# Two of three modulation groups summed on VectorE instead of TensorE, their weights loaded by GpSimd's queue, with the gate scans and the attention scores reordered

## The diff under test

Groups 2 and 3 are no longer in the trunk's chunks (24 are left, in a ring of five slots). Their weights come transposed, as 32 blocks of 128 rows by 1,024, through two buffers in the sixth slot. GpSimd's queue issues each block once its buffer is free. TensorE spreads each condition vector over all partitions once; VectorE multiplies each block by it, two passes for a block, one for each half of the tokens, with the sum along the row. The blocks are placed by number: 4 ahead of the convolution, 11 in the attention, 9 ahead of merge 8 and 8 ahead of merge 16. The gate scans move behind the first probabilities, and two late blocks instead of one stand ahead of each turn. The router's shift products move behind gate 23.

```diff
-RING = 6
+RING = 5
+MOD_SLOT = RING
+MOD_FIRST, MOD_BLOCKS, MOD_BUFS = 16, 32, 2
+BLOCKS_EARLY, BLOCKS_SCORED, BLOCKS_PROBS, BLOCKS_MERGE = 4, [2, 2, 2, 2], [0, 1, 1, 1], [9, 8]
...
 # SyncE, ahead of the first expert's chunks
+            sp.wait_ge(S["block_used"], MOD_BLOCKS)
+            load_expert(0, 0, MOD_SLOT)
...
 # GpSimd
+            arrived(pool, C_MOD_LAST)
+            for b in range(MOD_BLOCKS):
+                if b >= MOD_BUFS:
+                    pool.wait_ge(S["block_used"], b - MOD_BUFS + 1)
+                pool.dma_start(mod_buf[b % MOD_BUFS], w_mod_t[b]).then_inc(block_in[b % MOD_BUFS], 16)
...
 # VectorE
+            def mod_blocks(n):
+
+                for b in itertools.islice(blocks, n):
+                    dve.wait_ge(block_in[b % MOD_BUFS], 16 * (b // MOD_BUFS + 1))
+                    if b:
+                        dve.wait_ge(S["block_used"], b)
+                    w = mod_buf[b % MOD_BUFS]
+                    for s, product in ((0, unread), (1, w)):
+                        ins = dve.scalar_tensor_tensor(product, w, 1.0, cond_rows[:, s, :], ALU.mult, ALU.mult,
+                                                       accum_out=mod[:, MOD_FIRST + b, s:s + 1])
+                    ins.then_inc(S["block_used"], 1)
...
             for p in range(NH // 2):
                 att_probs(2 * p)
                 att_probs(2 * p + 1)
+                if p == 0:
+                    row_scans()
+                mod_blocks(BLOCKS_PROBS[p])
                 att_turned(2 * p)
                 att_turned(2 * p + 1)
                 if p < NH // 2 - 1:
                     att_scores(2 * p + 2)
                     att_scores(2 * p + 3)
+                mod_blocks(BLOCKS_SCORED[p])
                 att_out(p)
...
-            for u in range(8, 24):
+            mod_blocks(BLOCKS_MERGE[0])
+            for u in range(8, 16):
+                merge(u)
+            mod_blocks(BLOCKS_MERGE[1])
+            mod_finish()
+            for u in range(16, 24):
                 merge(u)
...
 # TensorE
-                for c in range(C_PROJ[i] + 1, C_PROJ[i + 1]):
-                    mod_sum(c)
...
+            def cond_spread(s):
+
+                if s:
+                    pe.wait_ge(S["cond_kept"], 2)
+                for k in range(KD):
+                    ins = pe.matmul(bank[2 + k // 4][:, (k % 4) * P:(k % 4 + 1) * P],
+                                    cond[:, k, s:s + 1].to_broadcast([P, P]), ident[:, :], start=True, stop=True)
+                ins.then_inc(S["cond_spread"], 1)
...
+            late_project(1)
             scores(0)
             for p in range(NH // 2):
-                late_project(4 * p + 1)
                 late_project(4 * p + 2)
+                late_project(4 * p + 3)
                 turn_probs(2 * p)
                 turn_probs(2 * p + 1)
                 if p < NH // 2 - 1:
                     scores(p + 1)
-                late_project(4 * p + 3)
                 if p < NH // 2 - 1:
                     late_project(4 * p + 4)
+                    late_project(4 * p + 5)
...
-            mod_turn(1)
-            mod_turn(2)
```

More of the change, by code:

```diff
@@ L1 @@
+import itertools
 from contextlib import ExitStack
@@ L39 @@
 CHUNK = 4096
-RING = 6
+RING = 5
+MOD_SLOT = RING
+Z_AT = (MOD_SLOT + 1) * CHUNK
 EXPERT_RING = 9
@@ L46 @@
 FINAL_SLOT = ((NE - 2) * PER_EXPERT + 3) % EXPERT_RING
-MOD_GROUPS, MOD_CHUNKS = 3, 4
+MOD_CHUNKS = 4
+MOD_FIRST, MOD_BLOCKS, MOD_BUFS = 16, 32, 2
 PROJ = ["cu", "cg", "qa", "ka", "va", "qm", "km", "vm", "om"]
@@ L50 @@
 BRANCHES = ["c", "a", "m"]
[L54 to L64, removed]
+C_MOD_LAST = MOD_CHUNKS - 1
+C_PROJ = [MOD_CHUNKS + i for i in range(len(PROJ))]
+C_MERGE = C_PROJ[-1] + 1
 C_OUT = C_MERGE + 3 * len(BRANCHES)
 N_TRUNK = C_OUT + 2
+FIRST_ISSUED = [0, 4, 1, 5, 2, 3]
+BLOCKS_EARLY, BLOCKS_SCORED, BLOCKS_PROBS, BLOCKS_MERGE = 4, [2, 2, 2, 2], [0, 1, 1, 1], [9, 8]
 GATES_AHEAD, GATES_AFTER = [[4], [5], [7], []], [[], [6], [], []]
@@ L83, with hybrid_layer @@
 N_TAB = T_ALL + 1
-def hybrid_layer(nc, trunk_w, w_gu, w_down, x_t, params, w_gate, b_gate, m_init, k_ctx_t, v_ctx,
+def hybrid_layer(nc, trunk_w, w_mod_t, w_gu, w_down, x_t, params, w_gate, b_gate, m_init, k_ctx_t, v_ctx,
                  c_init_t, rpb, w_router, b_router, b_gu, b_down, final_g,
@@ L114, in hybrid_layer @@
         first_tab = sb("first_tab", [1, 1], I32)
-        zf = big[:, RING * CHUNK:RING * CHUNK + 4 * len(PROJ) * TOK]
+        zf = big[:, Z_AT:Z_AT + 4 * len(PROJ) * TOK]
         z = zf.rearrange("p (a b) -> p a b", b=TOK)
@@ L146, in carve_all @@
             return out
-        tail = carve_all(big[:, RING * CHUNK + 4 * len(PROJ) * TOK:EXPERT_RING * CHUNK],
+        tail = carve_all(big[:, Z_AT + 4 * len(PROJ) * TOK:EXPERT_RING * CHUNK],
                          [("cinit", [2, MH, P + 1]), ("abias", [NH, L]), ("selrow", [MH, P], MH)])
@@ L177, in hybrid_layer @@
         att = carve_all(work, [("p", [2, 3 * L]), ("pt", [2, 3 * L])])
-        mod_rows = [work[:, at:at + 512] for at in (2048, 1536, 2048)]
-        mod_bank, turn_bank = [None, bank[5], bank[4]], [None, bank[0], bank[5]]
+        mod_slot = big[:, MOD_SLOT * CHUNK:(MOD_SLOT + 1) * CHUNK]
+        cond_rows = mod_slot[:, 0:2 * D].rearrange("p (s k) -> p s k", s=2)
+        mod_buf = [mod_slot[:, (2 + i) * D:(3 + i) * D] for i in range(MOD_BUFS)]
+        unread = work[:, 1536:1536 + D]
         part_rows = [work[:, 2048 + P * part:2048 + P * (part + 1)] for part in range(MOD_CHUNKS)]
@@ L225, in over @@
             return v.unsqueeze(2).to_broadcast([v.shape[0], v.shape[1], n])
-        chunk_in = [sem(f"chunk_in{i}") for i in range(RING)]
-        expert_in = [sem(f"expert_in{i}") for i in range(EXPERT_RING)]
+        slot_in = [sem(f"slot_in{i}") for i in range(EXPERT_RING)]
+        block_in = [sem(f"block_in{i}") for i in range(MOD_BUFS)]
         S = {}
@@ L238, in hybrid_layer @@
         S_("ones_made consts_made pads_made squared ssq ssq_split ssq_parted var root cond_sig cond_ready mod_kept mod_turned "
-           "mod_made h_ready bias_ready")
+           "mod_made cond_spread cond_kept block_used mod_summed h_ready bias_ready")
         S_("block_made proj_kept gates_summed gates_kept cg_sig glu_done f_abs f_exp f_log rows_ready w_ready "
@@ L267, in arrived @@
         def arrived(eng, c):
-            eng.wait_ge(chunk_in[slot_of(c)], 16 * (c // RING + 1))
+            eng.wait_ge(slot_in[slot_of(c)], 16 * (c // RING + 1))
         def expert_slot(e, j):
@@ L275, in expert_arrived @@
         def expert_arrived(eng, turn, e, j):
-            uses = TURN * PER_EXPERT // EXPERT_RING
-            eng.wait_ge(expert_in[expert_slot(e, j)],
-                        turn * (16 * uses) + 16 * ((e * PER_EXPERT + j) // EXPERT_RING + 1))
+            slot, uses = expert_slot(e, j), TURN * PER_EXPERT // EXPERT_RING
+            trunk_uses = len([c for c in range(N_TRUNK) if slot_of(c) == slot])
+            eng.wait_ge(slot_in[slot],
+                        turn * (16 * uses) + 16 * (trunk_uses + (e * PER_EXPERT + j) // EXPERT_RING + 1))
         def late_bank(t):
@@ L325, in _, with load_chunk @@
             sp.dma_start(par[:, :], params).then_inc(S["par_in"], 16)
+            def load_chunk(c):
+                if c >= RING:
+                    sp.wait_ge(S["chunk_used"], c - RING + 1)
+                sp.dma_start(ring[:, slot_of(c), :], trunk_w[c]).then_inc(slot_in[slot_of(c)], 16)
             for c in FIRST_ISSUED:
-                sp.dma_start(ring[:, slot_of(c), :], trunk_w[c]).then_inc(chunk_in[slot_of(c)], 16)
+                load_chunk(c)
             sp.dma_start(wgate[:, :, :], w_gate).then_inc(S["gatew_in"], 16)
@@ L334, in _ @@
             sp.dma_start(abias[:, :, :], rpb).then_inc(S["rpb_in"], 16)
[L335 to L347, removed]
+            for c in range(max(FIRST_ISSUED) + 1, N_TRUNK):
+                load_chunk(c)
+                if c == C_PROJ[3]:
+                    sp.dma_start(kctx[:, :, :], k_ctx_t).then_inc(S["ctx_in"], 16)
+                    sp.dma_start(vctx[:, :], v_ctx).then_inc(S["ctx_in"], 16)
+                if c == C_PROJ[4]:
+                    sp.dma_start(cinit[:, :, :, :], c_init_t).then_inc(S["cinit_in"], 16)
             def load_expert(e, i, j):
@@ L355, in load_expert @@
                              w[bass.ds(e, 1), at, :, :].rearrange("o p n -> (o p) n")
-                             ).then_inc(expert_in[slot], 16)
-            for j in range(PER_EXPERT):
-                if j == PER_EXPERT - 2:
+                             ).then_inc(slot_in[slot], 16)
+            sp.wait_ge(S["block_used"], MOD_BLOCKS)
+            load_expert(0, 0, MOD_SLOT)
+            for j in range(RING):
+                if j == RING - 2:
                     sp.wait_ge(S["merge_read"], 3 * KD)
@@ L367, in _ @@
                 sp.wait_ge(S["chunk_used"], N_TRUNK - RING + j + 1)
-                if j == PER_EXPERT - 1:
+                if j == RING - 1:
```

(102 more changed lines are left out.)

## The program it belongs to

```python
sh1, sc1, g1, sh2, sc2, g2 = jnp.split(silu(cond) @ w_mod + b_mod, 6, axis=-1)   # cond: one for each half
h = _rmsnorm(x, norm1_g) * (1 + sc1) + sh1
mix = merged(attention(h), convolution(h), mlstm(h)) @ w_out      # three branches, each with its gate
x = x + g1 * mix
h = _rmsnorm(x, norm2_g) * (1 + sc2) + sh2
x = x + g2 * _moe(h)                                              # 32 experts, 4 for each token
y = _rmsnorm(x, final_g)
```

## Where the time went without the edit

| | |
|---|---|
| time, median of 3 runs | 1302.04 us (1300.56 to 1302.74) |
| profiled execution, span (the only time kept of it) | 1300.9 us |
| TensorE busy | 1114.2 us (86%) |
| VectorE busy | 355.4 us (27%) |
| ScalarE busy | 233.9 us (18%) |
| GpSimd busy | 6.3 us |
| DMA, mean over the span | 366 GB/s, 476.32 MB |

### Its profile

The page is one execution under the profiler, slowest core; times in us unless marked ns, Lnnn a source line. Parts: engine busy times, 40 slices in busy tenths (PEclk is TensorE's granted clock), DMA queues, the critical chain, the costliest instruction groups (busy, mean ns, idle before and its releaser), DMA issues.

```text
span 1300.9 us, 25707 instructions
## 1 busy us (share of the span) xinstructions
PE 1114.2 (86%) x10302; PEld 571.8 (44%) x10303; DVE 355.4 (27%) x1027; ACT 233.9 (18%) x497; POOL 6.3 (0%) x24
## 2 busy tenths in 40 slices
PE   6999999999999979977996888776796787879894
PEld 4777887888853423332332323222232232323231
DVE  2189224420342212221221222211121122212122
ACT  2231236311131101110110101100010011111112
POOL 1000000000000000000000000000000000000000
PEclk8999999999999989998998899988898799999998
DMA  9999331434759999999999999999999999999996
GB/s 395 423 380 383 140 130 65 150 129 140 323 206 377 429 427 427 428 429 428 428 429 429 429 429 428 428 428 429 429 429 428 428 429 428 428 430 429 428 427 269
DMA packets 35493, 476.32 MB, mean 366 GB/s; under 512 B 3901, under 2 KB 5309, under 8 KB 6623
## 3 DMA queue, kind: packets, MB, share of 16 engines
q1 hardware_dynamic: 34048, 474.45, 86.9%
q10 hardware_dynamic: 1406, 1.32, 0.4%
HBM read 473.65 MB, written 2.10 MB: 366 GB/s over the span
## 4 chain that ended last, share of the span: by engine, by line
PE 53%; DMA 41%; DVE 3%; ACT 1%; issue 1%; DVEq 0%; SPq 0%; ACTq 0%
DMA big<-in_w_down 31%; PE low L1185 14%; PE bank L1696 13%; DMA big<-in_w_gu 10%; PE bank L1730 7%; PE low L1413 3%; PE low L1199 2%; PE bank L1185 2%; PE bank L1658 2%; PE bank L1622 1%; ACT h L452 1%; PE bank L1216 1%; PE bank L1703 1%; DMA big<-in_trunk_w 1%; PE bank L1244 1%
## 5 line engine op out<-in xcount | busy, mean ns | idle before, releaser
L1696 PE MATMUL bank<-big,h 128*32 128x512 f32 x2816 | 370.2, 655 | 90.3 <-DMA big<-in_w_gu 87.6
L1696 PEld LDWEIGHTS bank<-big,h 128*32 128x32 f32 x2816 | 83.2, 114 | 317.8 <-issue 180.5
L1730 PE MATMUL bank<-big,h 128*32 128x256 f32 x2816 | 173.9, 396 | 53.0 <-DMA big<-in_w_down 43.8
L1185 PE MATMUL low<-h,big 128*128 128x256 f32 x832 | 184.6, 381 | 0.0
L1185 PEld LDWEIGHTS low<-h,big 128*128 128x128 f32 x832 | 156.5, 190 | 24.7 <-issue 3.2
L452 ACT ACTIVATE h<-h 128x256 f32<-128x256 f32 x44 | 18.3, 416 | 721.1 <-DVE h L1131 721.1
L1730 PEld LDWEIGHTS bank<-big,h 128*32 128x32 f32 x2816 | 89.0, 113 | 124.4 <-DMA big<-in_w_down 48.6
L452 ACT ACT_TABLE_LOAD x68 | 87.2, 1283 | 5.0 <-PE bank L1449 1.7
L1142 DVE TENSOR_TENSOR side<-bank,h 128x512 f32<-128x512 f32 x44 | 30.4, 692 | 201.4 <-PE bank L1730 201.4
L1046 DVE TENSOR_SCALAR side<-iota,work 128x32 f32 (+1 forms) x90 | 17.4, 238 | 219.9 <-issue 219.9
L1064 DVE TENSOR_TENSOR side<-bank,side 128x256 f32<-128x256 f32 x45 | 19.1, 425 | 148.0 <-PE bank L1622 148.0
(11 more groups left out here) (276 smaller groups left out, 718.4 us busy)
## 6 DMA issues: line engine op xcount, KB each, us to landing
big<-in_w_gu SPq DMA_DIRECT2D x128, 2048.0 KB, 27.4
big<-in_w_down SPq DMA_DIRECT2D x64, 2048.0 KB, 27.2
big<-in_trunk_w SPq DMA_DIRECT2D x32, 2048.0 KB, 12.3
x<-in_x_t SPq DMA_DIRECT2D x1, 1024.0 KB, 4.9
out_y_tok<-x SPq DMA_DIRECT2D x4, 256.0 KB, 2.5
big<-in_c_init_t SPq DMA_DIRECT2D x1, 516.0 KB, 30.1
big<-in_rpb SPq DMA_DIRECT2D x1, 512.0 KB, 32.2
out_c_new<-big ACTq DMA_DIRECT2D x1, 512.0 KB
```

Of the source, the lines that this page charges most:

```text
L1185: ins = pe.matmul(to, w[:, k, b * P:(b + 1) * P], src[:, k, :], start=k == 0, stop=k == KD - 1)
L1696: ins = pe.matmul(up_sum(q), mo["xg"][:, k % 2, k // 2, :], up_weights(expert_slot(e, j), i, q), start=False, stop=k == KD - 1, skip_group ...
L1730: ins = pe.matmul(bank[7][q * SLOTS:(q + 1) * SLOTS, 0:QW], mo["actt"][:, k % 2, k // 2, :], down_weights(expert_slot(e, GU_CHUNKS + j), i ...
```

## A guess before measuring

TensorE was taken to bound the trunk; about 15 us saved there, against nine blocks delaying merge 8 from 282.6 to 285 or 291 us, summed to +2.5 to +9 us, likeliest +6: 1308 us, between 1299 and 1316 us.

## On the chip

Run time went up by 2.2%.

The changed kernel takes 1330.77 us (median of 4 runs, 1329.03 to 1332.28) against 1302.01 us: 1.0221 times as long, 95% interval 1.0206 to 1.0235. The prediction had said 1308 us, 1299 to 1316 us.

The account below looks back on a forecast made before the run.

Parts of the forecast that it names:

- TensorE bounds the trunk and about 15 us come off it: TensorE, almost without idle time from 30 to 338 us, loses 14.3 us of modulation sums and about 1 us of turns.
- VectorE reaches the scores about as much earlier as TensorE: Ahead of the convolution: gate scans leave that place, so VectorE reaches the scores earlier too; about 15 us free to win.
- Two blocks ahead of the last attention copy cost 4 us: In the attention: TensorE waits for that copy, and two blocks ahead of it take 4 us off the gain.
- Nine blocks delay merge 8, and TensorE gets two units ahead and waits: From branch output near 263 us, nine blocks take at least 22 us; merge 8 starts at 285 us, 291 with loads.
- Router products moved behind the wait cost 1 us: Behind the wait at merge 8: the router's shift products add 1 us, which two units done ahead give back.
- The last eight blocks hide behind 28 us of gates: Late trunk: VectorE's last eight blocks are covered by 28 us of gates.
- the likeliest case: Whole time: +6 us, within a sum of +2.5 to +9 us.
- the full sum with loads: Ahead of merge 8: at 3.3 us a block with loading, it starts at 291 us instead of 282.6 us.

## Afterwards

### Why the prediction was wrong

The time moved the way that was forecast, but much further: 28.8 us instead of 6. The main cause: nine blocks of the modulation stand on VectorE ahead of merge 8 (its addition for merge unit 8), and TensorE, which can run only two merge units ahead, waits 23.7 us for them. With those nine left out the trunk ended 28.4 us earlier (336.9 instead of 365.3 us; some 2 us of that came from loads that happened to land sooner); with the nine moved into VectorE's idle time and all work kept, the whole time fell from 1330.8 to 1307.4 us. The second cause is the four blocks ahead of the convolution: with them left out the trunk ended 11.8 us earlier. They took away most of the 15 us that TensorE had saved.

- **TensorE bounds the trunk and about 15 us come off it: right.** It was 15.5 us ahead at the turn of the attention's values. With the two bad groups of blocks left out the trunk ended 11.8 us before that of the old kernel.
- **VectorE reaches the scores about as much earlier as TensorE, because the gate scans left the place ahead of the convolution: wrong, and this step failed most.** The scans did go, but the four early blocks came in their place. I had put them into VectorE's idle time by their 2.5 us of work and not by their loads. The idle time ahead of the convolution ended at 60.3 us; the third and fourth block waited 10.3 and 3.8 us for loads, and the convolution's first operation came at 73.3 us (60.9 us with the four left out). TensorE waited 10.4 us for the first probabilities behind that convolution. The nine blocks so began at 275.3 us instead of the predicted 263 us, 12.3 us of the error; with the four left out they began at 263.6 us.
- **Two blocks ahead of the last attention copy cost 4 us: right in kind and size.** TensorE waited 3.4 us there, and 0.6 us before the change and once they were moved; 1.7 us came on top by the slower matmuls behind that wait.
- **Nine blocks delay merge 8, and TensorE gets two units ahead and waits: right.** The passes were sized right: 22.8 us when they ran without loads (predicted at least 22 us). The loads were sized too low: 31.5 us in all instead of 28 us. A block was assumed to land in 4 us; the median was 3.9 us, but single loads in that stretch took up to 9 us, and with two buffers VectorE has to wait for each late one. For an undisturbed load the Trainium skill says much the same: its page "DMA: Bandwidth & Descriptors", section "Anatomy of one DMA — SWDGE (gpsimd) path", gives 2.0 us plus the bytes at 436 GB/s, which for 512 KB is an estimate of 3.2 us; the shortest here took 3.3 us. A fit for one load alone doesn't tell of the 12 to 16 us beside other loads.
- **A term left out: TensorE's clock behind each wait.** The view of stretches of the changed kernel, the stall and the merge units behind it (stretch, length, busy time of TensorE, its weight loads, VectorE, ScalarE and GpSimd, granted clock, DMA share, GB/s):

```profile
275.00:308.00 33.00, 9.31 (x43) 7.89 (x42) 22.76 (x40) 0.95 (x2) 4.75 (x9) 0.71 0.51 191
308.00:322.00 14.00, 14.00 (x55) 11.94 (x55) 5.84 (x14) 0.00 (x0) 0.00 (x0) 0.84 0.17 50
```

  The granted clock, 1.00 (2.4 GHz) while TensorE was busy, fell during the wait, and the units behind it ran at a mean of 0.84, partly at the lower level of 1.2 GHz. The 48 matmuls that followed took 12.97 us; 64 took 13.98 us before, so 48 would take 10.5 us. That is 2.5 us. The two shorter waits cost the same way: behind the 10.4 us the granted clock was 0.79 (126.84 to 138 us), and TensorE's next 50 matmuls took 11.2 us instead of 8.7 us; behind the 3.4 us it was 0.73 (185.6 to 192 us), and 24 matmuls took 6.0 us instead of 4.4 us.
- **Router products moved behind the wait cost 1 us: right** (1.09 us). That two units done ahead give it back came true in part: from merge 8 to the next gates TensorE took 13.7 us against 11.8 us before, and without the 2.5 us of the clock it would have been 0.6 us less than before.
- **The last eight blocks hide behind 28 us of gates: right.** VectorE was done with them at 346.7 us, TensorE's gates ended at 348.2 us.

From the predicted 6 us to the trunk's 27.3 us: 2.4 us because the likeliest case was put below the full sum with loads, 8.4 us; 12.3 us of later start, nearly all of it by the early blocks; 3.5 us of loads among the nine; and 3 us behind merge 8 (2.5 us of clock and 1.1 us of router products, less the 0.6 us given back).

Two other parts of the change cost the trunk nothing that the trace shows. TensorE waited for no chunk of the smaller ring between 45 and 366 us. SyncE's first loads for the experts now wait for all blocks and began 52 us later (346.7 against 294.6 us), but the first product with the experts' weights came 42.2 us behind the end of the trunk, and 43.1 us before the change.

The time rose by 1.5 us more than the trunk (2.3 us in the profiled executions), and that lies at the very end. The experts' last weights landed at 1315.1 us against 1288.2 us, 26.9 us later, about as much as the trunk was late. Behind that landing come TensorE's last 56 matmuls, and they ran at a lower clock. The view of stretches for the old kernel, the changed one, and the version with all badly placed blocks moved:

```profile
1288.00:1292.50 4.50, 4.00 (x56) 1.81 (x56) 0.77 (x2) 0.15 (x1) 0.00 (x0) 1.00 0.03 9
```

```profile
1315.00:1322.00 7.00, 6.71 (x56) 2.61 (x56) 0.69 (x1) 0.04 (x1) 0.00 (x0) 0.57 0.01 3
```

```profile
1288.80:1296.50 7.70, 7.52 (x56) 2.78 (x56) 0.69 (x1) 0.03 (x1) 0.00 (x0) 0.50 0.01 3
```

This also tells why the version with the blocks moved, which makes the same 44 passes, was not faster than the old kernel (profiled spans of 1305.0 and 1300.9 us) though its trunk ended 1.2 us earlier: it lost 1.7 us in the output projection (96 matmuls took 22.67 instead of 20.99 us, at a granted clock of 0.84 in 336 to 347 us) and 3.5 us in the last 56 matmuls. Ahead of these TensorE had stood 2.9 us in the old kernel, 4.4 and 4.3 us in the other two; but with both groups of blocks left out it had stood 2.9 us, too, and its first 32 still took 3.35 us instead of 1.93 us. What sets the clock there stays open.

### What to carry to other kernels

Work moved from the bound engine to an idle one costs nothing only if it ends, loads included, inside the idle time that stands in that place; the mean load of an engine (VectorE was at 27%) says nothing on this. Go through each place with three numbers: the idle time there in the trace, the work, and the slowest load that the traffic beside it allows. And when something is freed ahead of a stage, look at what the same change puts in that place before counting the gain. A wait of TensorE can cost more than its length: behind three waits here the matmuls took 2.4, 1.7 and 2.5 us longer.

### What the hardware showed unexpectedly

Loads on GpSimd's queue fell far behind while SyncE's queue had chunks of 2 MB waiting. Between 52.3 and 71.0 us two blocks, 1.05 MB, landed at 56 GB/s, while all queues together moved 376 GB/s (52 to 72 us). The page's lines of the two queues (packets, MB, share of 16 engines' span):

```profile
q1 hardware_dynamic: 32896, 457.67, 82.0%
q0 software_dynamic: 4608, 16.78, 3.4%
```

A packet held 13.9 KB on SyncE's queue and 3.6 KB on GpSimd's, on average. The Trainium skill, page "DMA: Bandwidth & Descriptors", section "Queues, rings and completion order", says that each DMA engine goes round the queues packet by packet. Turn about, the small packets would get 3.6 of 17.5 KB, an estimate of 78 GB/s; the trace agrees in kind, with 56 GB/s. No run here changed the size of the packets or the queue, so this stays an inference.
